# Two-head products of the recurrence and the scores split into one product per head

### Which function is being tuned?

```python
def wkv7_scan(r, w, k, v, a, b):
    def step(S, inp):
        r_t, w_t, k_t, v_t, a_t, b_t = inp
        sa = jnp.einsum('bhvk,bhk->bhv', S, a_t)
        S = (S * w_t[:, :, None, :] + sa[..., None] * b_t[:, :, None, :]
             + v_t[..., None] * k_t[:, :, None, :])
        y = jnp.einsum('bhvk,bhk->bhv', S, r_t)
        return S, y
    S0 = jnp.zeros((bsz, h, n, n), jnp.float32)
    _, ys = lax.scan(step, S0, seqs)
    return jnp.moveaxis(ys, 0, 1)
```

### What was edited?

Every product of two heads becomes two products, one for each head. Head 0 uses rows 0 to 63 and head 1 rows 64 to 127 of the operands, and the outputs are ordered in the same way, head by head. The weights no longer have zero blocks, so nothing has to be cleared or spread: the copies `lqx` and `scx` are now filled by DMA, in three buffers in place of two, and the copy of the solved u on ScalarE is done head by head. The diff, with declarations, semaphore lists and clearing left out:

```diff
             ssq, w_log, bonus, og, decay, r_t = (a.sb(n, [P, T]) for n in ("ssq", "w_log", "bonus", "og", "decay", "r_t"))
-            lb = a.sb("lb", [P, NCH, 2, 2, C])
...
-                    pe.wait_ge(lb_ok, 4 * j + 4)
+                    pe.wait_ge(lb_ok, 2 * j + 2)
...
                         for c in range(8):
-                            last = nc.tensor.matmul(bank[6 + g][:, c * 64:(c + 1) * 64], lb[:, 8 * g + c, :, :, :].rearrange("p b h s -> p (b h s)"),
-                                                    lq[j % 2][:, 8 * g + c, :, :].rearrange("p a t -> p (a t)"), start=True, stop=True)
+                            for h in range(2):
+                                hs = slice(HD * h, HD * h + HD)
+                                last = nc.tensor.matmul(bank[6 + g][hs, c * 64:(c + 1) * 64], lb[hs, 8 * g + c, :, :].rearrange("p b s -> p (b s)"),
+                                                        lq[j % 2][hs, 8 * g + c, :, :].rearrange("p a t -> p (a t)"), start=True, stop=True)
                         last.then_inc(sc_mm, 1)
...
-                    for h in range(2):
-                        hs = slice(HD * h, HD * h + HD)
-                        nc.scalar.activation(lb[hs, :, 0, h, :], chunks(aa[hs, j, :]), ACT.Copy).then_inc(lb_ok, 1)
-                        nc.scalar.activation(lb[hs, :, 1, h, :], chunks(rkv[hs, 8 + j, :]), ACT.Copy).then_inc(lb_ok, 1)
+                    nc.scalar.activation(lb[:, :, 0, :], chunks(aa[:, j, :]), ACT.Copy).then_inc(lb_ok, 1)
+                    nc.scalar.activation(lb[:, :, 1, :], chunks(rkv[:, 8 + j, :]), ACT.Copy).then_inc(lb_ok, 1)
                     high(act, 9 + 3 * j)
                 for u in range(31, 34):
...
             state = a.sb("state", [P, PAIRS, HD])
-            lqx = [a.sb(f"lqx{u}", [P, PAIRS, 2, 2, C]) for u in range(2)]
-            scx = [a.sb(f"scx{u}", [P, PAIRS, 2, 2, C]) for u in range(2)]
-            lbx = [a.sb(f"lbx{u}", [P, PAIRS, P]) for u in range(2)]
-            ttx = [a.sb(f"ttx{u}", [2 * C, PAIRS, 2, C]) for u in range(2)]
+            STAGES = 3
+            lqx = [a.sb(f"lqx{u}", [P, PAIRS, 2 * C]) for u in range(STAGES)]
+            scx = [a.sb(f"scx{u}", [P, PAIRS, 2 * C]) for u in range(STAGES)]
+            lbx = [a.sb(f"lbx{u}", [P, PAIRS, HD]) for u in range(2)]
+            ttx = [a.sb(f"ttx{u}", [P, PAIRS, C]) for u in range(2)]
             uv = [a.sb(f"uv{u}", [P, PAIRS, HD]) for u in range(2)]
...
                 return bank[f] if f < DONE else bank[6 + f % 2]
 
-            def staging(c, what):
-
-                if c < 2:
-                    at = 256 + 64 * (2 * what + c)
-                    return yT[:, :, at:at + 64]
...
 
                 def stage(c):
-                    for what, scr in ((0, lq_scr), (1, sc_scr)):
-                        sp.dma_start(staging(c, what), scr[:, :, c, :].rearrange("j p e -> p j e")).then_inc(staged[c % 2], 16)
+                    for to, scr in ((lqx, lq_scr), (scx, sc_scr)):
+                        sp.dma_start(to[c % STAGES][:, :, :], scr[:, :, c, :].rearrange("j p e -> p j e")).then_inc(staged[c % STAGES], 16)
 
                 def load_solved(c):
                     for h in range(2):
-                        sp.dma_start(ttx[c % 2][C * h:C * h + C, :, h, :], t_of[c, h, :, :, :]).then_inc(tt_in[c % 2], 16)
+                        sp.dma_start(ttx[c % 2][HD * h:HD * h + C, :, :], t_of[c, h, :, :, :]).then_inc(tt_in[c % 2], 16)
 
...
                     high(act, FILL + f + 4)
 
-                def spread_chunk(c):
-
-                    act.wait_ge(staged[c % 2], 32 * (c // 2 + 1))
-                    if c >= 2:
-                        act.wait_ge(y_mm, 2 * (c - 1))
-                    x = c % 2
-                    lqc, scc = (staging(c, what).rearrange("p j (a t) -> p j a t", a=2) for what in (0, 1))
-                    for h in range(2):
-                        hs = slice(HD * h, HD * h + HD)
-                        nc.scalar.activation(lqx[x][hs, :, :, h, :], lqc[hs, :, :, :], ACT.Copy).then_inc(spread, 1)
...
                 for c in range(NCH):
                     for g in range(2):
                         act.wait_ge(u_mm, 2 * c + g + 1)
-                        nc.scalar.activation(uv[c % 2][0:2 * C, HP * g:HP * g + HP, :],
-                                             bank[2 + g][0:2 * C, 0:HP * HD].rearrange("p (j v) -> p j v", j=HP), ACT.Copy).then_inc(u_ok, 1)
+                        if c >= 2:
+                            act.wait_ge(y_mm, 2 * (c - 1))
+                        for h in range(2):
+                            us = slice(HD * h, HD * h + C)
+                            nc.scalar.activation(uv[c % 2][us, HP * g:HP * g + HP, :], bank[2 + g][us, 0:HP * HD].rearrange("p (j v) -> p j v", j=HP),
+                                                 ACT.Copy).then_inc(u_ok, 1)
                     if 1 <= c <= PAIRED:
                         f = fillers(c - 1)[1]
                         post(f)
                         ahead(f)
-                    if c + 1 < NCH:
-                        spread_chunk(c + 1)
...
                             src = slice(HD * h + C * half, HD * h + C * half + C)
-                            to = slice(HD * h + C * half, HD * h + C * half + C)
+                            to = slice(C * half, C * half + C)
                             for kind, arr in ((0, bh), (1, kh)):
-                                rs = slice(2 * C * kind + C * h, 2 * C * kind + C * h + C)
+                                rs = slice(HD * h + C * kind, HD * h + C * kind + C)
                                 nc.vector.transpose(lbx[c % 2][rs, :, to], arr[src, :, cs]).then_inc(turned, 1)
-                            nc.vector.transpose(uv[c % 2][2 * C + C * h:2 * C + C * h + C, :, C * half:C * half + C],
+                            nc.vector.transpose(uv[c % 2][HD * h + C:HD * h + 2 * C, :, to],
                                                 v[src, :, cs]).then_inc(turned, 1)
 
...
                             dve.wait_ge(u_mm, 2 * c - 1 + g)
-                        nc.vector.tensor_copy(qs[:, js, :], bank[g][0:2 * C, 0:HP * HD].rearrange("p (j v) -> p j v", j=HP)).then_inc(q_ok, 1)
+                        nc.vector.tensor_copy(qs[:, js, :], bank[g][:, 0:HP * HD].rearrange("p (j v) -> p j v", j=HP)).then_inc(q_ok, 1)
...
                                 nc.vector.transpose(yT[HD * h + C * half:HD * h + C * half + C, HP * g:HP * g + HP, C * c:C * c + C],
-                                                    bank[g][2 * C + C * h:2 * C + C * h + C, 0:HP * HD].rearrange("p (j v) -> p j v", j=HP)[:, :, C * half:C * half + C]).then_inc(y_ok, 1)
+                                                    bank[g][HD * h + C:HD * h + 2 * C, 0:HP * HD].rearrange("p (j v) -> p j v", j=HP)[:, :, C * half:C * half + C]).then_inc(y_ok, 1)
...
                 pe.wait_ge(yb_ok, 1)
                 for c in range(NCH):
-                    x = c % 2
+                    x, y = c % 2, c % STAGES
                     first = fillers(c)[0]
...
                             pe.wait_ge(y_ok, 8 * (c - 1) + 4 * g + 4)
                         for n in range(HP):
                             j = HP * g + n
-
-
-                            nc.tensor.matmul(bank[g][:, HD * n:HD * n + HD], lqx[x][:, j, :, :, :].rearrange("p a h t -> p (a h t)"), state[:, j, :],
-                                             start=(n == 0), stop=False, skip_group_check=True)
+                            for h in range(2):
+                                hs = slice(HD * h, HD * h + HD)
+                                nc.tensor.matmul(bank[g][hs, HD * n:HD * n + HD], lqx[y][hs, j, :], state[hs, j, :],
+                                                 start=(n == 0), stop=False, skip_group_check=True)
                     for g in range(2):
                         for n in range(HP):
                             j = HP * g + n
-                            last = nc.tensor.matmul(bank[g][0:2 * C, HD * n:HD * n + HD], scx[x][2 * C:P, j, 0, :, :].rearrange("p h t -> p (h t)"),
-                                                    uv[x][2 * C:P, j, :], start=False, stop=False, skip_group_check=True)
+                            for h in range(2):
+                                vs = slice(HD * h + C, HD * h + 2 * C)
+                                last = nc.tensor.matmul(bank[g][HD * h:HD * h + C, HD * n:HD * n + HD], scx[y][vs, j, 0:C], uv[x][vs, j, :],
+                                                        start=False, stop=False, skip_group_check=True)
                         last.then_inc(q_mm, 1)
                     filler(first, (0, 1))
                     pe.wait_ge(tt_in[x], 32 * (c // 2 + 1))
                     for g in range(2):
                         pe.wait_ge(q_ok, 2 * c + g + 1)
                         if c >= 1:
-                            pe.wait_ge(u_ok, 2 * (c - 1) + g + 1)
+                            pe.wait_ge(u_ok, 4 * (c - 1) + 2 * g + 2)
```

(91 more changed lines are left out.)

### What does the profiler show before the change?

How to read it: one execution, slowest core, us unless ns; L and a number is a source line. 1 busy time by engine, 2 the same in 40 slices (tenths; PEclk the granted TensorE clock), 3 DMA queues, 4 the chain that set the end, 5 groups by cost and what they waited for, 6 DMA issues and landing times. The chain is left out here.

```text
span 1365.7 us, 16475 instructions
## 1 busy us (share of the span) xinstructions
PE 1234.1 (90%) x6358; PEld 998.7 (73%) x6358; DVE 824.3 (60%) x1289; ACT 685.4 (50%) x976; POOL 45.1 (3%) x74
## 2 busy tenths in 40 slices
PE   4999999998869999999889799999957999999980
PEld 4986777777658888888767687875855888888860
DVE  2025555653875777667656653333346999999964
ACT  4138677761212333334248333323444888888851
POOL 1000000001000000000000000000003000000002
PEclk9999999998969999999989899999968999999995
DMA  7473344445243443445272543330059999999945
GB/s 237 139 220 116 106 137 143 127 125 154 81 116 78 110 105 91 111 114 144 62 292 94 179 144 80 89 111 16 1 196 274 395 400 400 399 397 399 399 190 200
DMA packets 242364, 244.85 MB, mean 179 GB/s; under 512 B 59315, under 2 KB 184397, under 8 KB 241005
## 3 DMA queue, kind: packets, MB, share of 16 engines
q1 hardware_dynamic: 237936, 229.93, 51.3%
q0 software_dynamic: 3712, 12.59, 2.5%
q10 hardware_dynamic: 637, 1.26, 0.3%
HBM read 208.06 MB, written 35.69 MB: 178 GB/s over the span
## 5 line engine op out<-in xcount | busy, mean ns | idle before, releaser
L225 PE MATMUL bank<-xn_hi,w_hi 128*128 128x512 f32 (+1 forms) x664 | 282.7, 426 | 9.2 <-DVE conv_y L886 4.5
L227 PE MATMUL bank<-xn_hi,w_lo 128*128 128x512 f32 (+1 forms) x664 | 263.9, 397 | 0.0
L226 PE MATMUL bank<-xn_lo,w_hi 128*128 128x512 f32 (+1 forms) x664 | 263.1, 396 | 0.0
L220 DVE TENSOR_TENSOR w_lo<-raw,w_hi 128x1024 fp32r<-128x1024 f32 (+1 forms) x107 | 130.1, 1216 | 170.2 <-ACT w_hi L215 169.4
L215 ACT ACTIVATE w_hi<-raw 128x1024 fp32r<-128x1024 f32 (+1 forms) x107 | 111.7, 1046 | 103.0 <-PE bank L227 102.8
L225 PEld LDWEIGHTS bank<-xn_hi,w_hi 128*128 128x128 f32 (+1 forms) x664 | 126.3, 190 | 46.7 <-issue 11.6
L226 PEld LDWEIGHTS bank<-xn_lo,w_hi 128*128 128x128 f32 (+1 forms) x664 | 126.4, 190 | 31.9 <-issue 6.9
L227 PEld LDWEIGHTS bank<-xn_hi,w_lo 128*128 128x128 f32 (+1 forms) x664 | 126.0, 190 | 29.3
L1067 DVE TENSOR_TENSOR xn_lo<-piece,xn_hi 128x1024 fp32r<-128x1024 f32 x76 | 88.7, 1216 | 5.1 <-ACT xn_hi L1062 5.1
L1062 ACT ACTIVATE xn_hi<-piece 128x1024 fp32r<-128x1024 f32 x76 | 77.8, 1059 | 19.0 <-PE bank L1594 19.0
L225 PE MATMUL bank<-act_hi,w_hi 128*128 128x512 f32 x192 | 78.3, 408 | 9.0 <-DVE act_lo L1380 9.0
(11 more groups left out here) (322 smaller groups left out, 2216.4 us busy)
## 6 DMA issues: line engine op xcount, KB each, us to landing
raw<-in_w_in SPq DMA_DIRECT2D x66, 512.0 KB, 4.1
piece<-in_w_e_up SPq DMA_DIRECT2D x10, 2048.0 KB, 16.3
piece<-in_w_e_down SPq DMA_DIRECT2D x10, 2048.0 KB, 17.6
piece<-in_w_e_gate SPq DMA_DIRECT2D x9, 2048.0 KB, 18.6
rkv<-in_w_e_gate SPq DMA_DIRECT2D x7, 2048.0 KB, 18.4
rkv<-in_w_e_down SPq DMA_DIRECT2D x6, 2048.0 KB, 17.9
rkv<-in_w_e_up SPq DMA_DIRECT2D x6, 2048.0 KB, 17.0
raw<-in_wkv_mem SPq DMA_DIRECT2D x16, 512.0 KB, 3.8
```

The costliest lines, as they stand in the source:

```text
L220: ops.tensor_tensor(w_lo[:, u % RING, :, 0:wide], raw[:, n % RAWS, :, 0:wide], w_hi[:, u % RING, :, 0:wide].bitcast(F32), ALU.subtract).th ...
L225: nc.tensor.matmul(out[0:wide, :], w_hi[:, n, k, 0:wide], hi[:, k, :], start=first, stop=False)
L226: nc.tensor.matmul(out[0:wide, :], w_hi[:, n, k, 0:wide], lo[:, k, :], start=False, stop=False)
L227: return nc.tensor.matmul(out[0:wide, :], w_lo[:, n, k, 0:wide], hi[:, k, :], start=False, stop=end)
```

### What were the times without the change?

| what | before |
| --- | --- |
| time, median of 3 runs | 1374.28 us |
| the profiled execution | 1367.64 us |
| its span in the profile | 1365.7 us |
| TensorE busy, whole span | 1234.1 us (90%) |
| VectorE busy, whole span | 824.3 us (60%) |
| ScalarE busy, whole span | 685.4 us (50%) |
| scores products (L411) | 130.4 to 309.9 us, 256 records |
| recurrence products (L988 to L1017) | 395.4 to 674.0 us, 5 x 256 records |

### What happened to the run time?

Faster: a run takes 2.7% less time than it did.

The changed kernel takes 1336.74 us (median of 4 runs, 1335.90 to 1337.64), the kernel before 1373.47 us (median of 4): a ratio of 0.9733, 95% interval 0.9716 to 0.975, or 36.7 us less.

The account below looks back on a forecast made before the run. The prediction took TensorE to bound the recurrence and the scores. Three sets save 36 us, the other three nothing, and about 5 us is given back, taking 1373.47 us to 1343 us, range 1328 to 1395 us.

Parts of the forecast that it names:

- The main cause: In all six product sets: the two heads' products overlap despite sharing a bank, so a 64-column pair costs about 134 ns.
- The products that were to save nothing: Three other recurrence sets, cut to 32 weight columns: no gain, since their 64 streamed columns stay.
- The size of the saving: Chunk by state, state update and scores: 3 x 128 pairs save 94 ns each, 36 us.
- The step that missed: Scores stage: TensorE as full as in the recurrence; only the shorter products' 94 ns per pair counted as gain.
- about 5 us given back: Two copies in place of one, and VectorE with less slack under it, return about 5 us of the saving.
- The other side: All six sets: issue or shared bank prevents overlap, a pair costs 268 ns, kernel 1441 us; chance of slower 0.21.
- balance at 181 ns: Cost of a two-head pair at which the change would neither gain nor lose: 181 ns.

### Why was the prediction right, and where two of its terms were off?

The forecast was 1343 us with a range of 1328 to 1395 us. The measured 1336.74 us is in the range, and the direction and the main mechanism held. Two terms were sized or placed wrong: what would come beside the shorter products, and where time would be given back. That the total fits as well as it does is in part luck, as the last paragraph but one shows.

**The main cause, which held.** The change makes two products of each product of two heads. The prediction said that the two, on other rows and other columns of the array, would run at the same time. They do, when they are neighbours in the order. Sixteen products with 64 weight columns take 1.07 us, where eight block-diagonal ones with 128 columns took 1.82 us. With the products of one head kept apart from the other's by filler (projections that TensorE works on between the steps), eight take the same 1.07 us. With only the order changed to head by head, everything else the same, the kernel took 1375.47 us, 0.24% over the kernel before: without neighbours nothing is left of the gain, so the narrower weights alone do not pay for twice the products. That the two heads share a bank of the accumulators did not hold them apart, since a pair takes no longer than one product alone (134 ns).

**The products that were to save nothing.** In three of the five steps of a chunk the weights went from 64 to 32 columns. The prediction took no gain there, since the 64 streamed columns stay. Each step went from 1.07 or 1.08 us to 1.01 or 1.02 us. One product alone takes nearly as long on 32 columns (127 ns) as on 64 (134 ns).

**The size of the saving.** The prediction had 94 ns for each of 3 x 128 pairs, 36 us, which is 1.50 us for a chunk and 1.50 us for a group of scores. Measured were 1.47 us (18.30 to 16.83 us, eleven chunks running) and 1.55 us (25.17 to 23.62 us). The chunk's number also holds 0.18 us won where the weights went to 32 columns and 0.2 us lost at two changes from filler to small products that were not counted.

**The step that missed: what comes beside the products.** Nothing was foreseen around the last group of scores. The stretch from this group to the first chunk gave 5.9 us, where the group's products were worth 1.6 us, and the stretch ahead of it 1.3 us. Before, TensorE idled 1.86 us ahead of the last scores, and then the scores and four microseconds of filler lay at a mean clock of 0.72 and 0.50 of full speed; after, it idled 0.54 us and kept the full clock. That accounts for some 3 us behind the group; 1.3 us have no place. With the scores alone put back to one product for both heads the wait and the low clock came back, and the kernel took 1355.28 us, 18.5 us more than the changed one, of which the products explain 12.4 us. But the clock fell in that run at one more group that had no wait ahead of it. So why it falls stays open, and this part of the gain is seen, not explained.

**The step that was right in size and only half right in cause: about 5 us given back.** The prediction put it on ScalarE's copies, two in place of one, and on VectorE's slack. Chunks 12 to 14, with one filler each, should have saved 4.4 us and became 1.56 us slower, 6 us in all. TensorE's weight load does wait for the copies, 0.4 us at most at a time, but the state update behind it starts 0.32 us after the filler, no later than the other steps. The larger part is one that was not foreseen. In the new order of the DMA queue a wait for the output products stands ahead of the stores of the gates; ScalarE waited 8.3 us for one of them, VectorE for ScalarE, and TensorE stood for 2.75 us in that chunk. With the stores moved ahead of that wait, chunks 13 and 14 took 24.19 in place of 28.51 us. What is left is some 1.7 us in three chunks with VectorE 90% busy, so that part of the reason stands.

**How much of the fit is luck.** By the measured sizes, eight groups of scores at 1.55 us and sixteen chunks at 1.47 us would give 35.9 us. The two profiled executions differ by 31.3 us. Some 5.7 us came on top around the last group of scores. Lost were 6.0 us in chunks 12 to 14, 1.1 us in chunk 0 (TensorE stands there for the solved matrix from memory, 3.81 us before and 5.71 us after) and 3.2 us from chunk 15 on, for which the traces show no cause. The forecast had none of these but the 5 us given back. By the medians, which differ by 36.7 us, nothing was given back on balance.

**The other side.** Without overlap the prediction had 268 ns for a pair, 1441 us, and a balance at 181 ns. The head-by-head order came out at 184 and 165 ns for a pair in the recurrence, and the kernel level with before, so the balance was well placed. With the heads fully apart in the recurrence alone the kernel took 1490.65 us, more than the 1441 us, since filler was put between them and the clock fell besides.

### What carries over to other kernels?

A block-diagonal product of two blocks wastes weight columns. Splitting it paid here only with the halves on other rows and columns of the array and as neighbours in the order; the same halves in another order cost all of the gain. Price it by the time from one group's start to the next for a group of the narrow shape, and count both halves as one. When the busiest engine gets faster, read the stretches with the least work to hide behind first: here the wait that appeared sat in the order of the DMA queue and came through an engine that is idle half of the time.
